# A hybrid gMLP / convolution layer on eight cores: channel-innermost GLU buffers, a new order for norm scales, and the final norm moved into the next tile

**Profiler page.** One profiled execution on the slowest core, in us unless ns is written; L12 is line 12 of the kernel. 1 busy time (PEld: TensorE's weight loads), 2 busy tenths in 40 slices (PEclk: granted clock), 3 DMA queues, 4 the chain that ended last, 5 costly groups with the idle time before them and its releaser, 6 DMA issues.

```text
span 4885.5 us, 82855 instructions; the slowest of 8 cores (4846.5 to 4885.5 us)
## 1 busy us (share of the span) xinstructions
PE 4577.9 (94%) x26261; PEld 2311.7 (47%) x26756; DVE 3037.2 (62%) x5086; ACT 2167.4 (44%) x4240; POOL 942.8 (19%) x1559
## 2 busy tenths in 40 slices
PE   6888799999999999999999999999999999999998
PEld 2434445445454454545445454454545445454453
DVE  4664675665756557575664756557575665756557
ACT  2243253553535445254453545445254453545444
POOL 1150040220302113030220302113030220302113
PEclk8899899999999999999999999999999999999999
DMA  9998997446464554746446464554746446474552
GB/s 176 162 181 199 232 214 243 159 164 220 143 242 151 189 196 145 238 148 222 166 164 219 145 241 146 192 196 145 242 147 222 166 163 208 156 242 145 168 197 100
DMA packets 279434, 902.88 MB, mean 185 GB/s; under 512 B 88160, under 2 KB 168416, under 8 KB 192224
## 3 DMA queue, kind: packets, MB, share of 16 engines
q1 hardware_dynamic: 205248, 839.32, 50.2%
q0 software_dynamic: 73760, 58.23, 9.1%
HBM read 857.12 MB, written 81.79 MB: 192 GB/s over the span
## 4 chain that ended last, share of the span: by engine, by line
PE 61%; DVE 10%; issue 8%; SPq 7%; DMA 6%; ACT 6%; POOL 1%; DVEq 0%; another core or an unknown queue 0%; ACTq 0%; POOLq 0%
PE ps L427 56%; SPq L605 6%; PE ps L673 3%; ACT arena L459 2%; DMA arena<-w_in 2%; DMA arena<-wscr 2%; DVE arena L721 1%; DVE arena L877 1%; PE ps L454 1%; ACT arena L874 1%; DVE arena L626 1%; DVE arena L777 1%; DMA arena<-w_o 1%; DMA arena<-w_down 1%; DVE arena L571 1%
## 5 line engine op out<-in xcount | busy, mean ns | idle before, releaser
L427 PE MATMUL ps<-arena 128*128 128x512 bf16 (+2 forms) x18961 | 4167.8, 377 | 156.3 <-DVE arena L626 37.8
L427 PEld LDWEIGHTS ps<-arena 128*128 128x128 bf16 x19456 | 1877.5, 99 | 2334.7 <-issue 288.4
L877 DVE SCALAR_TENSOR_TENSOR arena<-ps,arena 128x511 f32<-128x511 f32 x704 | 524.1, 744 | 121.4 <-ACT arena L874 101.8
L880 DVE SCALAR_TENSOR_TENSOR arena<-ps,arena 128x510 f32<-128x510 f32 x704 | 526.4, 748 | 77.1 <-DVE arena L877 5.0
L432 ACT ACTIVATE arena<-arena 128x1024 bf16<-128x1024 f32 x256 | 274.3, 1071 | 571.3 <-DVE arena L922 368.4
L874 ACT ACTIVATE arena<-ps,arena 128x512 f32<-128x512 f32 x704 | 504.3, 765 | 20.9 <-PE ps L427 20.9
L436 POOL TENSOR_TENSOR arena<-arena 128x1 f32<-128x1 f32 x256 | 197.9, 779 | 1491.0 <-DVE arena L434 1491.0
L889 POOL TENSOR_TENSOR arena<-arena 128x512 bf16<-128x512 f32 x352 | 448.3, 1274 | 66.5 <-ACT arena L887 15.3
L887 ACT ACTIVATE arena<-arena 128x512 f32<-128x512 f32 x352 | 221.6, 630 | 507.1 <-POOL arena L883 506.9
L459 ACT ACTIVATE arena<-ps,arena 128x128 bf16<-128x128 bf16 x1536 | 413.0, 423 | 21.4 <-PE ps L454 21.3
L764 ACT ACTIVATE arena<-ps 128x512 f32<-128x512 f32 x256 | 148.4, 599 | 538.2 <-DVE arena L777 270.2
(11 more groups left out here) (82 smaller groups left out, 2760.7 us busy)
## 6 DMA issues: line engine op xcount, KB each, us to landing
arena<-wscr SPq DMA_DIRECT2D x634, 1024.0 KB, 6.1
wscr<-arena SPq DMA_DIRECT2D x44, 1024.0 KB, 9.9
arena<-x SPq DMA_DIRECT2D x64, 512.0 KB, 8.9
out<-arena SPq DMA_DIRECT2D x16, 2048.0 KB, 12.3
arena<-wscr SPq DMA_DIRECT2D x29, 768.0 KB, 4.3
arena<-w_in POOLq DMA_DIRECT2D x20, 1024.0 KB, 26.5
arena<-arena SPq DMA_DIRECT2D x512, 32.0 KB, 3.0
arena<-w_up POOLq DMA_DIRECT2D x32, 512.0 KB, 25.6
```

What stands on the lines that cost most here:

```text
L427: e.matmul(_o, lhsT=_l, rhs=_r, start=_s, stop=_t))
L877: P.op("dve", (lambda e, acc=acc, bk=bk, w1=w1: e.scalar_tensor_tensor(out=acc[:, 1:512], in0=bank(bk)[:, 0:511], scalar=w1, in1=acc[:, 1: ...
L880: P.op("dve", (lambda e, acc=acc, bk=bk, w0=w0: e.scalar_tensor_tensor(out=acc[:, 2:512], in0=bank(bk)[:, 0:510], scalar=w0, in1=acc[:, 2: ...
```

**Starting point.**

| what | value |
|---|---|
| median of 3 runs | 4922.96 us (4876.9 to 5340.99) |
| time of the profiled execution | 4887.4 us |
| its span, slowest core | 4885.5 us |
| PE (matmul) busy | 4577.9 us, 94% |
| DVE (VectorE) busy | 3037.2 us, 62% |
| ACT (ScalarE) busy | 2167.4 us, 44% |
| POOL (GpSimd) busy | 942.8 us, 19% |
| DMA from hardware queue, share of 16 engines | 50.2% |
| packets under 512 B, of all | 88160 of 279434 |
| granted TensorE clock, eight cores | 0.978 to 0.985 |

**Task.**

```python
h = rmsnorm(x, g_mix)
u, v, a_b, gl_b, gate_a, gate_b = split(h @ w_in)
v = layernorm(gelu(v), ln_v_g, ln_v_b)
mix = einsum(tril(w_s), chunks(v)) + b_s           # 128-token chunks, 8 groups
y_a = (gelu(u) * mix) @ w_a_out
glu = a_b * sigmoid(gl_b)
c = causal_dwconv(glu, conv_b_w, conv_b_b)         # depthwise, 31 taps
y_b = silu(layernorm(c, ln_b_g, ln_b_b)) @ w_b_out
x = x + (sigmoid(gate_a) * y_a + sigmoid(gate_b) * y_b) @ w_o
h = rmsnorm(x, g_ffn)
gate, val = split(causal_dwconv(h @ w_up, ffn_conv_w, ffn_conv_b))   # 3 taps
x = x + (gelu(gate) * val) @ w_down
pe = rmsnorm(p @ w_ple, g_ple)
x = x + pe * sigmoid(rmsnorm(x, g_pg) @ w_pg)
return rmsnorm(x, g_final)
```

**Change tried.** Six things are changed. `GS` and `GP` have another layout: for each group of 32 channels the four chunks of a half lie side by side for each token, so that the spread moves 1,024 contiguous bytes per partition where it moved four runs of 256, the GLU product writes every fourth element and reads its inputs in order, and the convolution's stationary slice takes every fourth element. In the second and third norm, the scale of group `ts - 1` is recorded ahead of the statistics of group `ts`. The v normalisation of a group is recorded after the statistics of the next. The four products of the final norm move from the end of the tile into the next tile's first four GLU chunks, and the output store with them, ahead of the first spread; the loads of the next `x` move from every second GLU chunk to the last four. The second norm's transposes of group 2 are recorded between the two halves of the embedding product.

```diff
--- before.py
+++ after.py
-    GP = buf([32, 136], BF16)
+    GP = buf([8, 136 * 4], BF16)
...
-    GS = buf([8, 4, 128], BF16, a3 + 8192)
+    GS = buf([2, 4, 512], BF16, a3 + 8192)
...
-    pend_store = []
-
-    def flush_store():
-        while pend_store:
-            r0, ob = pend_store.pop(0)
-            out_evs.append(P.dma("os", (lambda e, r0=r0: e.dma_start(out=out_d[r0:r0 + T, :].rearrange("(ts p) d -> p ts d", p=128), in_=ob.ap)),
-                                 reads=[ob.r()], writes=[]))
+    pend_fin = []
+
+    def fin_scale(ts):
+        if not pend_fin:
+            return
+        r0, xb = pend_fin[0]
+        rs = NSC["fin"][ts][2]
+        P.op("dve", (lambda e: e.scalar_tensor_tensor(out=OUTB.ap[:, ts, :], in0=xb.ap[:, ts, :], scalar=rs.ap,
+                                                      in1=GFINB.ap, op0=ALU.mult, op1=ALU.mult)),
+             reads=[xb.r(ts), rs.r(), GFINB.r()], writes=[OUTB.r(ts)])
+        if ts == 3:
+            pend_fin.pop(0)
+            out_evs.append(P.dma("os", (lambda e: e.dma_start(out=out_d[r0:r0 + T, :].rearrange("(ts p) d -> p ts d", p=128), in_=OUTB.ap)),
+                                 reads=[OUTB.r()], writes=[]))
...
+
+        def v_norm(ts):
+            gv = GV.ap[:, ts % 2, :]
+            mv, lv = MV[ts % 2], LV[ts % 2]
             P.op("dve", (lambda e, gv=gv, mv=mv, lv=lv, ts=ts: e.tensor_scalar(out=NBF.ap[:, ts, :], in0=gv, scalar1=mv.ap[:, 0:1],
                                                                             scalar2=lv.ap[:, 1:2], op0=ALU.subtract, op1=ALU.mult)),
                  reads=[GV.r(ts % 2), mv.r(), lv.r()], writes=[NBF.r(ts)])
         for ts in range(4):
             v_ts(ts)
+            if ts >= 1:
+                v_norm(ts - 1)
+        v_norm(3)
...
-        flush_store()
...
-            c0 = 4 * h
             for i in range(PH):
                 for q in range(4):
-                    dst = GP.ap[32 * i:32 * i + 32, :, :].rearrange("p (c q) n -> p c q n", q=4)[:, c0:c0 + 4, q, 8:136]
-                    src = GS.ap[32 * q:32 * q + 32, c0:c0 + 4, i, :]
+                    dst = GP.ap[32 * i:32 * i + 32, 4 * h + q, 32:544]
+                    src = GS.ap[32 * q:32 * q + 32, h, i, :]
                     P.dma(gsem, (lambda e, dst=dst, src=src: e.dma_start(out=dst, in_=src)),
-                          reads=[GS.r(c0, 4)], writes=[("gp", i, h, q)])
+                          reads=[GS.r(h)], writes=[("gp", i, h, q)])
             for i in range(PH):
...
-                P.op("dve", (lambda e, q=q, c=c, bka=bka: e.tensor_tensor(out=GS.ap[:, c, :, :], in0=bank(bka).rearrange("p (n i) -> p i n", i=PH),
-                                                                         in1=SQ.ap[:, q, :].rearrange("p (n i) -> p i n", i=PH), op=ALU.mult)),
-                     reads=[("ps", bka), SQ.r(q)], writes=[GS.r(c)])
-                if c % 2 == 1 and ti + 1 < ntile:
-                    load_x(ti + 1, c // 2)
+                P.op("dve", (lambda e, q=q, c=c, bka=bka: e.tensor_tensor(out=GS.ap[:, c // 4, :, :].rearrange("p i (n c) -> p n i c", c=4)[:, :, :, c % 4],
+                                                                         in0=bank(bka).rearrange("p (n i) -> p n i", i=PH),
+                                                                         in1=SQ.ap[:, q, :].rearrange("p (n i) -> p n i", i=PH), op=ALU.mult)),
+                     reads=[("ps", bka), SQ.r(q)], writes=[GS.r(c // 4)])
+                if c < 4:
+                    fin_scale(c)
+                elif ti + 1 < ntile:
+                    load_x(ti + 1, c - 4)
             release(na)
             release(ng)
             spread(blk_i)
...
-                    fns.append(lambda e, o=bv[:, :, 32 * q:32 * q + 32], l=GP.ap[:, g, 8 - k:136 - k], r=w_k, k=k:
+                    fns.append(lambda e, o=bv[:, :, 32 * q:32 * q + 32], l=GP.ap[:, 4 * (c // 4) + q, :].rearrange("p (n c) -> p n c", c=4)[:, 8 - k:136 - k, c % 4], r=w_k, k=k:
                                e.matmul(o, lhsT=l, rhs=r, start=(k == 0), stop=(k == 8)))
...
-            P.op("pool", (lambda e: e.tensor_copy(out=GP.ap[:, :, 0:8], in_=GP.ap[:, :, 128:136])),
+            P.op("pool", (lambda e: e.tensor_copy(out=GP.ap[:, :, 0:32], in_=GP.ap[:, :, 512:544])),
...
-            norm_stats(XB, ts, "n2")
             if ts >= 1:
                 norm_scale(XB, ts - 1, "n2")
+            norm_stats(XB, ts, "n2")
             if ts >= 2:
                 norm_apply(XB, ts - 2, "n2", "n2T", scale=False)
...
         norm_scale(XB, 3, "n2")
-        norm_apply(XB, 2, "n2", "n2T", scale=False)
         n, wv, wr = get_block()
         for ts in range(4):
+            if ts == 2:
+                norm_apply(XB, 2, "n2", "n2T", scale=False)
             for half in range(2):
                 bk = next_bank()
...
-            norm_stats(XB, ts, "n3")
             if ts >= 1:
                 norm_scale(XB, ts - 1, "n3")
+            norm_stats(XB, ts, "n3")
             if ts >= 2:
                 norm_apply(XB, ts - 2, "n3", "n3T", scale=False)
...
-        for ts in range(4):
-            rs = NSC["fin"][ts][2]
-            P.op("dve", (lambda e, ts=ts, rs=rs, XB=XB: e.scalar_tensor_tensor(out=OUTB.ap[:, ts, :], in0=XB.ap[:, ts, :], scalar=rs.ap,
-                                                                       in1=GFINB.ap, op0=ALU.mult, op1=ALU.mult)),
-                 reads=[XB.r(ts), rs.r(), GFINB.r()], writes=[OUTB.r(ts)])
-        pend_store.append((r0, OUTB))
+        pend_fin.append((r0, XB))
         if ti == ntile - 1:
-            flush_store()
+            for ts in range(4):
+                fin_scale(ts)
```

More of the change, by code:

```diff
@@ L551, in build_nc @@
         if tt == 0:
-            P.op("pool", (lambda e: e.memset(GP.ap[:, :, 0:8], 0.0)), reads=[], writes=[("gph",)])
+            P.op("pool", (lambda e: e.memset(GP.ap[:, :, 0:32], 0.0)), reads=[], writes=[("gph",)])
             P.op("pool", (lambda e: e.memset(HC.ap, 0.0)), reads=[], writes=[HC.r()])
```

**After the run.** Run time went up by 4.4%.

The changed kernel is slower: 5119.61 us median of four runs (5109.65 to 5123.4), a ratio of 1.0445 to the kernel before, 95% interval [1.0358, 1.0533].

A forecast was written before the change was run, and what follows sets the result against it. The prediction took TensorE to bound the kernel, with time won or lost only where its matmul runs stop. Gains of 38, 20 and 15 us, together 73, took 4922.96 us to 4850 us, range 4795 to 4990.

The forecast's parts named there:

- The final products in GLU slots with room on VectorE, -38 us: V stage: moving the four final products lets VectorE free PSUM banks sooner, ending TensorE's 37.8 us wait; -38 us.
- The strided reads of the 1075 ns GLU product made contiguous, in the same -38 us: GLU product on VectorE: contiguous reads, with the moved final products, take back the whole 37.8 us wait; -38 us together.
- Half of the 42.4 us that the convolution waits for weights, -20 us: Convolution: wider spreads shorten the wait for weight blocks queued behind them; only half counted because the store lands there; -20 us.
- The scales come earlier, ScalarE's four copies take some of it back, -15 us: Second and third norms: earlier scales cut the transposes' 70.7 us wait, but ScalarE copies delay the second's eviction; -15 us.
- The rival that the prediction named: Convolution: strided weight loads no longer hide, adding 170 us, about 5020 us; slower by over 2% given 0.20.

**Why the prediction was wrong.**

**The outcome and its cause.** The prediction was 4850 us, between 4795 and 4990, a gain of 73 us from a median of 4922.96; measured were 5119.61 us, and the ratio 1.0445 [1.0358, 1.0533] is a loss. (That median lies 51 us above the lowest time of the kernel before, 4871.96; this isn't what missed.) Three parts of the change cost the time, and with these three put right together, and the rest kept, 208 of the 238 us by lowest times are gone: ratio 1.0034 [0.999, 1.0078]. The largest is the move of the four final-norm products and the 2 MB output store into the GLU stage: put back alone, it gives 86 us. The second is the order in which the GLU product writes: walked token by token alone, it gives 65 us. The third is the split of the embedding product: undone alone, 46 us. They sum to 197 of the 208 us that all three give together.

**The final products in GLU slots with room on VectorE, -38 us.** The prediction took back all of the 37.8 us that PE waited for GLU products. The mechanism was right in part: with the GLU product written token by token, and the final products still in the GLU stage, that wait is 8.6 us. What failed is that the step looked at VectorE alone and that the store, which moves with the products, was priced only in the next term, at half of a gain of 42.4 us. Before, the store was issued at the start of the GLU stage; now it is issued at its end. Of the 17 MB that move from the start of the GLU stage through the convolution, 4 MB have shifted from the GLU stage, with a DMA share of 0.72, into the convolution's stretch, where the DMA engines were already 95% busy. About 2 MB of them are the store itself. About 1 MB are the later loads of x, which stay late in the kernel with the three parts put right, where 6.9 and 10.1 MB move in the two stretches (7.9 and 8.9 before). The rest are weights, which the queue now issues behind the store. In the changed kernel the convolution stood 191.4 us in all for the spread, the DMAs that bring it the GLU result. That it is the bytes and not just their order was seen when the store was recorded behind the first spread (the product in token order in both kernels): the wait for the spread fell from 163.4 to 18.7 us, that for the weights of the matmuls interleaved with the convolution rose from 8.6 to 170.8, and the lowest time stayed (5044.85 and 5040.22 us). On each DMA engine, the Trainium skill says (DMA: Bandwidth & Descriptors, "Queues, rings and completion order"), descriptors of one issuing engine's queue are consumed in ring order. The trace agrees: the spread's median landing is 10.4 us with the store ahead of it and 3.1 us with the store behind it.

**The strided reads of the 1075 ns GLU product made contiguous, in the same -38 us.** This was read as a gain, and the product went to 2426 ns. Only the reads had been weighed. In the new nest most writes fall 1,024 bytes from the one before; with the nest turned round, so that writes step 8 bytes and reads 16 bytes, the same product on the same layout takes 1302 ns. The store, and the first spread behind it, wait for four such products and the four final products between them: 4 x 2.03 + 4 x 1.36 = 13.6 us of VectorE (by start-to-start times in the changed kernel's timeline). The four products alone took 4.00 us before. The first spread goes out 9.8 us later than before. The Trainium skill (Vector Engine (DVE) Microarchitecture Reference, "Measured stream behaviour on trn2") has 1.71 ns per column for a 32-bit destination that hops 4 KiB every element, and 2.50 to 2.51 where both sources, or the destination alone, step 24 words. For 512 columns that would make an estimated 876 to 1285 ns. Neither row is this case, and the measurement decides: 2426 ns with a 16-bit destination hopping 1,024 bytes.

**Half of the 42.4 us that the convolution waits for weights, -20 us.** That wait did fall at its old place: 17.7 us in the changed kernel, and 3.4 us when the three costs were put right. But a wait of 50.2 us for the weights of the matmuls interleaved with the convolution had appeared by then, with the lowest time 29 us over the kernel before, so nothing of this term came. The prediction named the store's new place as a risk and priced it at half of this term; products and store put back alone gave 86 us, more than the whole term.

**The scales come earlier, ScalarE's four copies take some of it back, -15 us.** The two sides were right and their sum had the wrong sign: undoing the split of the embedding product alone gave 46 us. In the changed kernel the wait for the scales had fallen by 46.1 us, and the wait for the eviction had risen by 69.5 us (6.0 to 75.5). What was left out besides is the clock: from the last `w_o` product to the end of the second norm's transposes, with a stop of 3.71 us, the granted clock averaged 0.77 against 1.00 without the split, and the 16 matmuls behind the stop took 5.19 us where 16 of that form take 2.76. The earlier scale alone is a gain there: in the tiles looked at the stretch is 10.05 us without the split, 11.93 in the kernel before and 14.62 with it. Before, one stop of 3.18 us went with a mean clock of 0.86; without the split two stops of 1.23 and 1.13 us left it at 1.00.

**The rival that the prediction named**, 4608 strided weight loads that no longer hide and 5020 us, had the right direction for a wrong reason; that it named the right side is luck. The loads went from 100 to 118 ns and still hide: 36 convolution matmuls take 2.17 us at full clock before and after.

**What stays open.** Putting back the final products and the store was one edit. That the final products' part of it is small rests on two kernels with the product in token order: with the products in the GLU stage and the store behind the spread, the spread was issued 20.8 us after the start of the GLU stage, and 20.9 us with the products back at the end of the tile. With the slow product this was not tried. The remaining 0.34% [-0.1%, 0.8%], 29 us by the lowest times, was not taken apart. The parts that stay are not each free: the second norm's stretch is 1.88 us shorter than before in the tile looked at, an estimated 30 us in 16 tiles, so about as much must be lost elsewhere. Beside the 50.2 us for weights, PE there waits 18.5 us in 30 stops for ScalarE to take v out of PSUM, a wait that the kernel before doesn't have. The later loads of x and the later v normalisation may be behind these; neither was tried alone.

**What to carry to other kernels.**

Before a transfer is moved, multiply rate by length for the stretch that it leaves and the stretch that it enters: where the DMA was full here, the added megabytes came back as a wait of whoever needed the next transfer, and reordering the queue only changed who waited. When a layout is turned for the DMA's sake, price the write side of the engine that fills it, and try both nests of the loop, since the same bytes cost 2426 or 1302 ns. Work put into a gap of TensorE has to be followed on the engine that evicts it, and a stop like those of 3.71 and 11.16 us here is to be charged with the half clock behind it.

**What the runs showed of the hardware that was not expected.**

- VectorE's 128x512 product from PSUM and SBUF into bf16: 1075 ns with reads 16 bytes apart and contiguous writes, 1302 ns with the same reads and writes 8 bytes apart, 2426 ns with contiguous reads and writes 1,024 bytes apart (where the step wraps, further).
- A stationary operand with elements 8 bytes apart lengthens the weight load from 100 ns to between 115 and 119 and leaves the pace of 128x128 matmuls, about 60 ns at full clock, as it was.
- After the 11.16 us stop the granted clock was 0.50 for the next 3.8 us, the lower of the two levels, and the 36 matmuls that followed took 4.00 us where 36 take 2.17. After the 3.71 us stop it was 0.50 too. After stops of 1.23 and 1.13 us it stayed at 1.00.
